# S5 phase of an eight-core decoder step: front reordered, three output places, convolution table moved in two parts

## Chip, cores and metric

One Trainium2 chip, all eight of its cores, one launch. Every core runs the same program on its own share of the work and none waits for another. The metric is the device time of the slowest core in microseconds: 1150.4 us before (median of three runs, 1150.03 to 1152.27).

## What is computed

One inference step of a two-layer decoder. The first layer is an S5 diagonal state-space mixer with a gated output, the second a dilated sliding-window attention; each is followed by a squared-ReLU MLP. The change touches only the S5 mixer, whose core is, cut down:

```python
xr = einsum('ntgc,gpc->ntgp', ug, bbr); xi = einsum('ntgc,gpc->ntgp', ug, bbi)
_, _, hr, hi = lax.associative_scan(combine, (a_r, a_i, xr, xi), axis=1)
y = einsum('ntgp,gcp->ntgc', hr, c_re) - einsum('ntgp,gcp->ntgc', hi, c_im)
y = gelu(y.reshape(n, t, D_MODEL) + d_skip * uf)
```

`ug` is the RMS-normed input in 64 groups of 16 channels, each with 64 complex states; there are 1024 prompt positions and 8 samples of 4 new positions. All of it is float32.

## The kernel before

The program has two blocks with a barrier between them: the S5 phase (`s5_phase`, to 179.4 us of the profiled span) and the layers, which the change leaves alone. The five engines have instruction streams written out by hand; semaphores (`f.<name>`) are the only order between them, and each engine runs its own stream strictly in order. SP issues most transfers.

The S5 phase cuts the 1024 positions into 128 chunks of L = 8. Its steps, in the order of the data:

1. **Front.** DVE makes powers of the state matrix (`pw`, signal `pw_made`) and the input matrix `bb` (L720 to L722, from `braw`, which POOL first multiplies by the gain at L481). DVE's `make_e` (L736) makes the matrix E in eight pieces, PE turns each (`turn_e`, L837), ACT keeps it (`keep_e`). Beside this ACT squares the input in four quarters (`square`, L544), PE adds the squares up over channels (`sums`, L825, a 128x128 block matrix as the stationary operand), ACT takes the root (`root`) and DVE makes the inverse norms (`root_sums`, signal `r_kept`), with which DVE scales three quarters of the input and POOL the fourth (L767, L490).
2. **Increments.** PE multiplies E with the input (`increments`, L856, eight pieces of 16), ACT keeps each piece with three copies (`keep_increments`, L561 to L563, signal `inc_kept`). Between pieces ACT also spreads `bb` into the block matrix BBLK (`spread_b`, L593, signal `params`), which POOL must have zeroed (L495, signal `b_zero`).
3. **Convolution table.** W, the output matrix times powers, is made by `make_w` (L339 to L341), pieces 0 and 1 on DVE, 2 and 3 on POOL. PE makes the table K from BBLK, W and DGM (L886 to L893, four parts, signal `k_done`; it waits for `params`, all eight `inc_kept`, `dgm_made` and W), ACT keeps it (L608, `k_kept`), SP writes it to DRAM (L458, `k_written`), and 16 fetches (`copy_t`, L318; eight on SP, eight on ACT) bring it back as the block-triangular table T (signal `t_in`).
4. **Scan.** DVE (23 of 32 state columns) and POOL (9) run eight steps of a segment scan (`scan_step`, L350 to L354), then DVE carries the ends over (`carry`), and `moved` says that the starts are in place. POOL must have made the small power tables (signal `lf_made`, L505 to L520) before its scan, as its stream stands.
5. **Samples.** PE adds the samples' outputs (L924, L931, the latter with T), ACT applies gelu (L619), PE turns the rows (L944), ACT keeps them (L623, signal `ys_kept`).
6. **Outputs**, eight pieces k of 128 channels. `take_u(k)` multiplies the input with T (L909), `take_states(k)` adds the states times W (L957), ACT applies gelu (`gelu`, L633), PE turns the result (`turn_y`, L280), ACT writes the rounded part into XH (`high`, L644 and L649, with a blend from DVE at L813 in between), DVE the rest into XL (`low`, L797). PSUM has four pairs of banks; piece k has the pair `k % 4`, so pieces 3 and 7 lie in banks 6 and 7, which also hold the scratch of the state correction. Before `take_states(k)` the states of piece k must be corrected (`fix`, eight DVE or POOL instructions; DVE pieces 0 to 3, POOL 4 to 7). The order is written out: PE does `take_u` 0 to 2 after the samples, `take_u(3)` after all of DVE's corrections; ACT does `high(0)` only after `take_u(3)` (`t_read`), as XH lies over T.

## Time and profile before

| | us |
|---|---|
| median of three runs | 1150.4 |
| the profiled execution, its own time | 1161.6 |
| its span (core 6, the slowest of 1131.2 to 1159.5) | 1159.5 |
| of it the S5 phase, to the first instruction of the layers | 179.4 |
| PE busy over the span | 1031.6 (89%) |
| DVE busy over the span | 823.6 (71%) |
| ACT, POOL busy | 478.8 (41%), 389.2 (34%) |

A row of the timeline gives the start, the busy time, the engine, the line of the kernel, the operation with the tiles it writes and reads, the shape, and the count; what stands in brackets is how long the engine was idle just before and what ended that. On PE each float32 matmul appears as two records, so "x32" in L825, L856, L909 or L957 is 16 instructions; a turn (L837, L280) appears once.

### The profile page before, as it was taken

Reading aid. Unit: us, or ns where it says so; the run is one execution under the profiler, and the core shown is the slowest. Engines: PE = TensorE matmul, PEld = TensorE weight load, DVE = VectorE, ACT = ScalarE, POOL = GpSimd, SP = SyncE. Lnnn points to the kernel's source line nnn. Section 1 sums busy time; section 2 is a strip of 40 time slices with the busy share of each in tenths; the row PEclk is TensorE's granted clock in tenths of the full one; section 3 lists DMA queues with packets and bytes.
Section 4 is the critical chain, followed back from the end, with each engine's and each line's share of the span. In section 5 each row is a group of like instructions: output and inputs, shape, how many; then the busy total and the mean of one; then the engine's idle time right before and its main releaser. Section 6 shows DMA issues by size and latency. Waiting matters only on the chain.

```text
span 1159.5 us, 20021 instructions; the slowest of 8 cores (1131.2 to 1159.5 us)
## 1 busy us (share of the span) xinstructions
PE 1031.6 (89%) x8310; PEld 993.7 (86%) x8310; DVE 823.6 (71%) x1174; ACT 478.8 (41%) x690; POOL 389.2 (34%) x309
## 2 busy tenths in 40 slices
PE   4694698999877989999999999899989999899996
PEld 4684588999877989898989898899987887899996
DVE  8888743235679896979787889675346565689775
ACT  4270153223543445353535353554202233466653
POOL 5596820002468455554647362152100000000000
PEclk9885687899989999999999999999997999999998
DMA  6007113122121222121222222311493220587740
GB/s 202 1 17 176 43 37 115 69 74 74 37 73 37 73 74 75 71 102 49 106 73 73 73 74 73 132 49 62 144 310 146 81 103 38 184 291 251 255 146 24
DMA packets 19673, 118.44 MB, mean 102 GB/s; under 512 B 3040, under 2 KB 4960, under 8 KB 6528
## 3 DMA queue, kind: packets, MB, share of 16 engines
q1 hardware_dynamic: 17328, 109.60, 27.7%
q0 software_dynamic: 1104, 6.52, 1.7%
q10 hardware_dynamic: 1152, 1.05, 0.5%
q8 instruction: 66, 1.08, 0.4%
q14 instruction: 23, 0.19, 0.1%
HBM read 114.48 MB, written 2.68 MB: 101 GB/s over the span
## 4 chain that ended last, share of the span: by engine, by line
PE 55%; DVE 14%; issue 8%; DMA 4%; ACT 2%; POOL 2%; DVEq 0%; POOLq 0%; ACTq 0%
PE PS L2670 9%; PE PS L2375 5%; PE PS L2378 5%; PE PS L2376 5%; PE PS L2671 4%; PE PS L2425 4%; DVE WL L1919 3%; PE PS L2426 3%; PE PS L2427 3%; DVE H L1996 3%; DMA SMASK<-c_smask 3%; PE PS L2545 3%; DVE BOP L1980 2%; PE PS L2587 2%; PE PS L2627 2%
## 5 line engine op out<-in xcount | busy, mean ns | idle before, releaser
L2425 PE MATMUL PS<-XBH,WH 128*128 128x322 f32 x448 | 141.7, 316 | 13.1 <-DVE HR L1976 7.8
L2407 PE MATMUL PS<-BOP,WH 128*128 128x322 f32 x392 | 127.0, 324 | 29.1 <-DVE H L1996 24.0
L2426 PE MATMUL PS<-XBL,WH 128*128 128x322 f32 x448 | 140.7, 314 | 0.0
L2427 PE MATMUL PS<-XBH,WL 128*128 128x322 f32 x448 | 140.4, 313 | 0.0
L2409 PE MATMUL PS<-BOP,WL 128*128 128x322 f32 x392 | 124.9, 319 | 0.0
L2408 PE MATMUL PS<-BOP,WH 128*128 128x322 f32 x392 | 124.7, 318 | 0.0
L2407 PEld LDWEIGHTS PS<-BOP,WH 128*128 128x128 f32 x392 | 76.8, 196 | 35.3 <-issue 35.3
L1919 DVE TENSOR_TENSOR WL<-RAW,WH 128x1024 fp32r<-128x1024 f32 x60 | 96.7, 1615 | 7.8 <-ACT WH L1608 7.8
L2425 PEld LDWEIGHTS PS<-XBH,WH 128*128 128x128 f32 x448 | 85.9, 192 | 14.8 <-DVE WL L1919 8.8
L2375 PE MATMUL PS<-XH,WH 128*128 128x322 f32 x288 | 90.7, 321 | 3.4 <-PEq L2720 3.4
L2376 PE MATMUL PS<-XL,WH 128*128 128x322 f32 x288 | 90.6, 320 | 0.0
L1608 ACT ACTIVATE WH<-RAW 128x1024 fp32r<-128x1024 f32 x60 | 63.0, 1050 | 60.2 <-PE PS L2409 38.8
L1468 POOL TENSOR_TENSOR S<-RAW 128x1024 f32<-128x1024 f32 x15 | 39.5, 2634 | 140.7 <-DMA RAW<-w_split 113.8
L2426 PEld LDWEIGHTS PS<-XBL,WH 128*128 128x128 f32 x448 | 86.4, 193 | 0.0
L2427 PEld LDWEIGHTS PS<-XBH,WL 128*128 128x128 f32 x448 | 86.0, 192 | 0.0
L2408 PEld LDWEIGHTS PS<-BOP,WH 128*128 128x128 f32 x392 | 77.0, 197 | 0.0
L2409 PEld LDWEIGHTS PS<-BOP,WL 128*128 128x128 f32 x392 | 76.9, 196 | 0.0
L1919 DVE TENSOR_TENSOR WL<-S,WH 128x1024 fp32r<-128x1024 f32 x45 | 64.8, 1441 | 8.7 <-ACT WH L1608 8.7
L2670 PE MATMUL PS<-XMX,PIECE 128*128 128x328 f32 x256 | 67.9, 351 | 1.2 <-DVE XMX L2265 1.2
L2378 PE MATMUL PS<-XH,WL 128*128 128x322 f32 x288 | 68.4, 320 | 0.0
L2670 PE MATMUL PS<-HIDX,PIECE 128*128 128x328 f32 x256 | 67.5, 350 | 0.0
L1608 ACT ACTIVATE WH<-S 128x1024 fp32r<-128x1024 f32 x45 | 47.3, 1051 | 36.9 <-PE PS L2427 16.4
(425 smaller groups left out, 2843.4 us busy)
## 6 DMA issues: line engine op xcount, KB each, us to landing
RAW<-w_split SPq DMA_DIRECT2D x46, 1024.0 KB, 4.9
RAW<-w_whole SPq DMA_DIRECT2D x26, 1024.0 KB, 6.7
RING<-w_whole SPq DMA_DIRECT2D x22, 1024.0 KB, 5.8
U<-x_turned SPq DMA_DIRECT2D x4, 1040.0 KB, 13.5
H<-x_cols SPq DMA_DIRECT2D x1, 2576.0 KB, 10.8
MASK<-c_mask POOLq DMA_DIRECT2D x1, 1728.0 KB, 16.2
KC<-cache_k POOLq DMA_DIRECT2D x1, 1152.0 KB, 22.0
VCACHE<-cache_v POOLq DMA_DIRECT2D x1, 1152.0 KB, 27.6
```

Of the source, the lines that this page charges most:

```text
L1608: copy(quarter(s.wh, i), weights(c, kind)[p], ACT.Copy).then_inc(s.w_hi, 1)
L1919: tt(quarter(s.wl, i), weights(c, kind)[p], f32(quarter(s.wh, i)), ALU.subtract).then_inc(s.w_lo, 1)
L2375: mm(out, wh, xh[:, k, c], start=(k == 0), stop=False)
L2376: mm(out, wh, xl[:, k, c], start=False, stop=False)
L2378: ins = mm(out, wl, xh[:, k, c], start=False, stop=(k == kn - 1))
L2407: mm(out, wh[:, at], bh[:, k], start=(k == 0 and p not in ONTO[DOWN]), stop=False, skip_group_check=True)
L2408: mm(out, wh[:, at], bl[:, k], start=False, stop=False, skip_group_check=True)
L2409: ins = mm(out, wl[:, at], bh[:, k], start=False, stop=(k == 1), skip_group_check=True)
L2425: mm(out, wh[:, at], bh[:, k], start=(k == 0 and p not in ONTO[UP]), stop=False, skip_group_check=True)
L2426: mm(out, wh[:, at], bl[:, k], start=False, stop=False, skip_group_check=True)
L2427: ins = mm(out, wl[:, at], bh[:, k], start=False, stop=(k == KT // 2 - 1), skip_group_check=True)
L2670: mm(z_wide(z), w[:, 0, k % KT], x[:, k].rearrange("p a n -> p (a n)"), start=(k == first), stop=False)
```

## The change

Front. POOL's product of `braw` and the gain goes to DVE, with the gain copied into PSUM by ACT, and the factors `z` are kept in PSUM. The sums of squares use a 32-column stationary operand, so that four matmuls write four 32-row strips side by side, and one more matmul (`norms`) adds the strips up after ACT has copied them (`keep_parts`). The inverse norms are taken before the sixth piece of E instead of before the fourth. POOL makes its second piece of W and zeroes BBLK after the small power tables instead of before them; ACT spreads `bb` after the fifth and the seventh piece of the increments instead of after the first and third.

Table. K is laid out in two parts (pieces 0 to 2 and 3 to 7). Each is written to DRAM and fetched on its own: part 0 as soon as two of the four table parts are kept, with all its eight fetches on SP, part 1 with four on SP and four on ACT. PE does `take_u(2)` and the samples of pieces 0 to 2 while part 1 is still to come, and turns the sample rows between `take_u(0)` and `take_u(1)`.

Outputs. Piece k has the pair `k % 3`, so banks 6 and 7 stay scratch, and `take_u(k)` waits for `low(k - 3)`. DVE corrects the even pieces, POOL the odd ones, and DVE's corrections of pieces 4 and 6 stand between its first `low` steps. `high(0)` no longer waits for T; `high(5)` waits for the last `take_u`.

```diff
-KROW = KT // 2 * GC
-T_IN = 16 * 2 * L
-FIX_DVE = 4
+T_PARTS = (3, 5)
+T_ROW = [n * GC for n in T_PARTS]
+T_OFF = 0, L * T_ROW[0]
+T_IN = 16 * L
+FIX_DVE, FIX_POOL = range(0, KT, 2), range(1, KT, 2)
+SLOTS = 3
...
+        self.g_ps = m.ps[:, 5, :].rearrange("p (q c) -> p q c", c=GC)
+        self.z_ps = m.ps[:, 7, 0:2 * NQ].rearrange("p (i q) -> p i q", i=2)
...
-        bank = 2 * (k % 4)
+        bank = 2 * (k % SLOTS)
...
     # SP
-        sp.wait_ge(f.k_kept, 4)
-        sp.dma_start(kd.rearrange("x c b n -> (x c) b n"), s.ksb[:].rearrange("p b t m c -> p b (t m c)")).then_inc(f.k_written, 16)
-        sp.wait_ge(f.t_zero, 4)
-        sp.wait_ge(f.k_written, 16)
-        for t in range(0, L, 2):
-            copy_t(sp, t)
+        for b in range(2):
+            sp.wait_ge(f.k_kept, 2 * b + 2)
+            part = slice(T_OFF[b], T_OFF[b] + L * T_ROW[b])
+            sp.dma_start(kd.rearrange("x c n -> (x c) n")[:, part], s.kall[:, part]).then_inc(f.k_written, 16)
+            sp.wait_ge(f.t_zero, 2 * b + 2)
+            sp.wait_ge(f.k_written, 16 * b + 16)
+            for t in range(0, L, b + 1):
+                copy_t(sp, b, t)
...
     # POOL
-        pool.wait_ge(f.b_in, 32)
-        for i in range(2):
-            gb = nc.gpsimd.tensor_tensor(s.braw[:, i], s.braw[:, i], s.gb[:], ALU.mult)
-        gb.then_inc(f.gb_made, 1)
...
         nc.gpsimd.tensor_tensor(x_groups(3), x_groups(3), bc(s.rsb[:], 1, 16), ALU.mult).then_inc(f.u_pool, 1)
-        make_w(nc.gpsimd.tensor_tensor, step, 3, s.wap, s.wbp, f.w_pool)
-        pool.wait_ge(f.w_pool, 2)
-
-        pool.wait_ge(f.et_turned, 8)
-        nc.gpsimd.memset(s.bblk[:], 0.0).then_inc(f.b_zero, 1)
...
         ins.then_inc(f.lf_made, 1)
+        make_w(nc.gpsimd.tensor_tensor, step, 3, s.wap, s.wbp, f.w_pool)
+        pool.wait_ge(f.w_pool, 2)
+
+        pool.wait_ge(f.et_turned, 8)
+        nc.gpsimd.memset(s.bblk[:], 0.0).then_inc(f.b_zero, 1)
...
     # ACT
-        square(0)
+        act.wait_ge(f.b_in, 32)
+        nc.scalar.activation(s.g_ps, s.gb[:], ACT.Copy).then_inc(f.g_kept, 1)
...
-        for k in range(1, 4):
+        for k in range(3):
             square(k)
         keep_e(0)
+        square(3)
+        keep_e(1)
+        keep_parts()
+        keep_e(2)
         root()
-        keep_e(1)
-        for ch in range(2, 8):
+        for ch in range(3, 8):
             keep_e(ch)
...
             keep_increments(c)
-            if c in (0, 2):
-                spread_b(c // 2)
+            if c in (4, 6):
+                spread_b(c // 2 - 2)
...
         def high(k):
             act.wait_ge(f.y_turned, k + 1)
+            if k == 5:
+                act.wait_ge(f.t_read, 1)
...
-        for k in range(3):
-            gelu(k)
-        act.wait_ge(f.t_read, 1)
+        gelu(0)
+        gelu(1)
         high(0)
+        gelu(2)
         high(1)
-        for k in range(3, KT):
-            gelu(k)
-            high(k - 1)
-            if k == 5:
-                ahead.high(act)
+        for k in range(2, 5):
+            high(k)
+            gelu(k + 1)
+        gelu(6)
+        high(5)
+        ahead.high(act)
+        high(6)
+        gelu(7)
         high(KT - 1)
...
     # DVE
-            if ch == 3:
+            if ch == 5:
                 root_sums()
...
+        correct(0)
+        correct(1)
+        take_low(0)
+        correct(2)
+        take_low(1)
+        correct(3)
+        for k in range(2, KT):
+            take_low(k)
...
     # PE
-            for j in range(16):
-                mm = nc.tensor.matmul(s.sum_ps, s.blk[:], s.sqx[:, k % 2, j], start=(k == 0 and j == 0), stop=(k == 3 and j == 15))
+            for j in range(4):
+                for x in range(4):
+                    mm = nc.tensor.matmul(s.part_ps[32 * x:32 * x + 32], s.blk[:, 0:32], s.sqx[:, k % 2, 4 * j + x],
+                                          start=(k == 0 and j == 0), stop=(k == 3 and j == 3))
...
-        for k in range(3):
-            sums(k)
+        sums(0)
+        sums(1)
         turn_e(0)
+        sums(2)
+        turn_e(1)
         sums(3)
-        for ch in range(1, 8):
+        turn_e(2)
+        norms()
+        for ch in range(3, 8):
             turn_e(ch)
...
-            if k == 3:
-                pe.wait_ge(f.corrected, FIX_DVE)
-            elif k > 3:
-                pe.wait_ge(f.x_lo, k - 3)
+            if k >= SLOTS:
+                pe.wait_ge(f.x_lo, k - SLOTS + 1)
...
-        pe.wait_ge(f.t_in, T_IN)
+        pe.wait_ge(f.k_kept, 4)
+        pe.wait_ge(f.t_in[0], T_IN)
+        take_u(2)
         for k in range(KT):
+            if k == T_PARTS[0]:
+                pe.wait_ge(f.t_in[1], T_IN)
...
-        for k in range(3):
-            take_u(k)
+        take_u(0)
         pe.wait_ge(f.ys_rows, 2)
...
         mm.then_inc(f.ys_turned, 1)
+        take_u(1)
...
         f.turn_y(pe, 1)
+        take_u(3)
         f.turn_y(pe, 2)
-        take_u(3)
```

How the change moves instructions, engine by engine:

POOL, from the scaling of its quarter of the input (U, at L490 before and L502 after) on. WAP, WBP and W are `make_w`, BBLK the block matrix, DGR to DGM the diagonal part of the table, PT, SCR, LS and LF the small power tables. Before:

```order
L490 TENSOR_TENSOR U_144<-U_144,RSB 128x2080
L339 TENSOR_TENSOR WAP<-PW,CRI 128x1024
L340 TENSOR_TENSOR WBP<-PW,CRI 128x1024
L341 TENSOR_TENSOR W<-WAP,WBP 128x8x128
L339 TENSOR_TENSOR WAP<-PW,CRI 128x1024
L340 TENSOR_TENSOR WBP<-PW,CRI 128x1024
L341 TENSOR_TENSOR W<-WAP,WBP 128x8x128
L495 MEMSET BBLK 128x2048
L498 TENSOR_TENSOR DGR<-DGR 32x32
```

And now, at the end of the small tables:

```order
L527 TENSOR_SCALAR LF<-LS 128x32
L353 TENSOR_TENSOR WAP<-PW,CRI 128x1024
L354 TENSOR_TENSOR WBP<-PW,CRI 128x1024
L355 TENSOR_TENSOR W<-WAP,WBP 128x8x128
L353 TENSOR_TENSOR WAP<-PW,CRI 128x1024
L354 TENSOR_TENSOR WBP<-PW,CRI 128x1024
L355 TENSOR_TENSOR W<-WAP,WBP 128x8x128
L533 MEMSET BBLK 128x2048
L364 TENSOR_TENSOR XTMP<-LAM,XS 128x2x144 x2
```

Six products and the zeroing went from ahead of the 50-odd small instructions to behind them, directly ahead of the scan (L364).

ACT, in the increments (XS and SX are kept increments, BBLK<-BB is `spread_b`), now:

```order
L578 ACTIVATE XS<-PS 128x2x4x112 [waits s5_inc_done]
L579 ACTIVATE XS<-PS 128x2x4x16
L580 ACTIVATE SX<-PS 128x2x4
L614 ACTIVATE BBLK<-BB 64x64x16 [waits s5_b_zero]
L578 ACTIVATE XS<-PS 128x2x4x112 [waits s5_inc_done]
L579 ACTIVATE XS<-PS 128x2x4x16
L580 ACTIVATE SX<-PS 128x2x4
```

The first three rows are the fifth piece, the last three the sixth; before, the same `spread_b` stood between the first and the second piece.

DVE, at the first outputs (L447 to L450 is half a correction, FIRST<-AB the blend of `take_low`, XL its `low`), now:

```order
L850 TENSOR_TENSOR FIRST<-AB 128x96 [waits s5_sided,s5_corrected]
L831 TENSOR_TENSOR XL<-GS,XH 128x4 [waits s5_x_hi]
L831 TENSOR_TENSOR XL<-PS,XH 128x3x4x16 x2
L831 TENSOR_TENSOR XL<-PS,XH 128x2x5x16
L831 TENSOR_TENSOR XL<-FIRST,XH 128x96
L447 TENSOR_TENSOR PS<-XS,PS 128x420
L448 TENSOR_TENSOR XS<-XS,PS 128x7x4x15 [waits s5_step_v]
L449 TENSOR_TENSOR PS<-XS,PS 128x420 [waits s5_step_v]
L450 TENSOR_TENSOR XS<-XS,PS 128x7x4x15 [waits s5_step_v]
```

Before, all four corrections stood in one run ahead of the first blend; now the third and the fourth stand behind the first and the second `low`.

## Rows read from the trace of the kernel before

**Rows 1.** Windows, core 6, the S5 phase in stages; columns are named in the first line.

```profile
core 6: us, PE busy (x) PEld busy (x) DVE busy (x) ACT busy (x) POOL busy (x), PEclk, DMA share, GB/s
...
76.42:85.17 8.75, 8.72 (x323) 7.49 (x324) 8.45 (x11) 8.46 (x8) 8.23 (x36) 0.81 0.01 4
85.17:105.84 20.67, 3.96 (x259) 2.62 (x257) 17.58 (x19) 0.00 (x0) 19.18 (x27) 0.59 0.73 141
105.84:129.43 23.59, 14.10 (x432) 13.42 (x432) 17.18 (x41) 2.57 (x4) 10.11 (x12) 0.64 0.48 162
129.43:179.39 49.96, 42.96 (x400) 39.47 (x400) 28.54 (x73) 21.87 (x73) 21.24 (x23) 0.73 0.07 22
```

**Rows 2.** Timeline, the front: DVE and POOL side by side.

```profile
7.48 1.25 DVE L708 TENSOR_TENSOR SCR<-SCR 128x32 f32<-128x32 f32 x1
...
12.48 2.40 POOL L339 TENSOR_TENSOR WAP<-PW,CRI 128x1024 f32<-128x1024 f32 x1 [2.49 <-DVE PW L376]
12.92 2.52 DVE L721 TENSOR_TENSOR PB<-BRAW,SCR 128x512 f32<-128x512 f32 x1
...
21.40 4.88 DVE L736 TENSOR_TENSOR ET<-PS,BB 128x512 f32<-128x512 f32 x8
```

**Rows 3.** Timeline, norms and increments of the front.

```profile
17.27 1.94 ACT L544 ACTIVATE SQX<-U 128x2080 f32<-128x2080 f32 x1 [1.26 <-DMA U<-x_turned]
...
36.57 4.24 POOL L490 TENSOR_TENSOR U<-U,RSB 128x2080 f32<-128x2080 f32 x1 [9.59 <-issue]
36.69 6.78 DVE L767 TENSOR_TENSOR U<-U,PS 128x2080 f32<-128x2080 f32 x3
...
45.92 5.70 PE L837 MATMUL PS<-IDENT,ET 128*128 128x128 f32 x32 [8.85 <-DVE ET L736]
```

**Rows 4.** Timeline, POOL and DVE from 51 to 85 us.

```profile
51.40 2.37 POOL L341 TENSOR_TENSOR W<-WAP,WBP 128x1024 f32<-128x1024 f32 x1
...
59.04 1.81 POOL L495 MEMSET BBLK<- 128x2048 f32 x1 [5.27 <-PE PS L837]
...
71.78 1.23 DVE L341 TENSOR_TENSOR W<-WA,WB 128x1024 f32<-128x1024 f32 x1
71.82 1.30 POOL L370 TENSOR_TENSOR SCR<-PT 128x32 f32<-128x32 f32 x1
...
73.20 0.25 POOL L375 TENSOR_TENSOR PT<-SCR 128x32 f32<-128x32 f32 x1
...
84.97 1.31 POOL L350 TENSOR_TENSOR XTMP<-LAM,XS 128x288 f32<-128x288 f32 x2
```

**Rows 5.** Timeline, the convolution table: kept, written, fetched, used.

```profile
80.62 0.38 ACT L608 ACTIVATE KSB<-PS 128x256 f32<-128x256 f32 x1
...
89.47 7.95 SPq L318 DMA_DIRECT2D T<-k_dram  x8
...
105.84 3.64 PE L931 MATMUL PS<-T,U 128*32 128x64 f32 x128 [15.91 <-DMA T<-k_dram]
```

**Rows 6.** Timeline, from the samples to the first output.

```profile
109.59 1.28 ACT L619 ACT_TABLE_LOAD   x1 [24.44 <-PE PS L931]
...
116.80 1.05 PE L944 MATMUL PS<-IDENT,YSR 32*32 32x32 f32 x94
...
123.65 0.69 DVE L807 COPY PS<-PT 128x512 f32<-128x512 f32 x1 [4.26 <-ACT GS L623]
...
129.43 3.79 PE L957 MATMUL PS<-W,XS 64*128 64x128 f32 x32 [6.12 <-DVE XS L436]
```

**Rows 7.** Timeline, two output pieces in the steady part.

```profile
157.29 0.58 ACT L644 ACTIVATE AB<-PS,SIDE 128x96 f32<-128x96 f32 x2
...
159.61 2.43 PE L957 MATMUL PS<-W,XS 64*128 64x128 f32 x32
159.64 0.25 DVE L797 TENSOR_TENSOR XL<-FIRST,XH 128x96 fp32r<-128x96 f32 x1
...
165.37 2.43 PE L957 MATMUL PS<-W,XS 64*128 64x128 f32 x32
```

More of the change, by code:

```diff
@@ L156, in __init__ @@
         self.e = at("E", [128, NQ, 2, 128], F32, EY_AT)
-        self.t = at("T", [128, 2, 8, L, KT // 2, GC], F32, EY_AT)
+        t = at("T", [128, 8 * L * KT * GC], F32, EY_AT)
+        self.t_zero = t[:].rearrange("p (b n) -> p b n", b=4)
+        self.t = [t[:, 8 * off:8 * off + 8 * L * row].rearrange("p (x t m c) -> p x t m c", x=8, t=L, c=GC)
+                  for off, row in zip(T_OFF, T_ROW)]
         self.y1 = at("Y1", [128, 3, L, 128], F32, H_AT + 20640)
@@ L164, in __init__ @@
         self.bblk = at("BBLK", [128, NQ, 2, 32], F32, H_AT + 12288)
-        self.ksb = at("KSB", [128, 2, L, KT // 2, GC], F32, RAW_AT + 8192)
+        self.kall = at("KSB", [128, L * KT * GC], F32, RAW_AT + 8192)
+        self.ksb = [self.kall[:, off:off + L * row].rearrange("p (t m c) -> p t m c", t=L, c=GC) for off, row in zip(T_OFF, T_ROW)]
         self.ysr = at("YSR", [128, KT, TS, 32], F32, RAW_AT)
@@ L219, in t_of @@
     def t_of(self, g, n=L):
-        return self.t[:, g // 32, g % 8, 0:n, g // 8 % 4, :]
+        part, at = divmod(g // 8, T_PARTS[0]) if g // 8 < T_PARTS[0] else (1, g // 8 - T_PARTS[0])
+        return self.t[part][:, g % 8, 0:n, at, :]
     def u2v(self):
@@ L531, in _ @@
         pool.wait_ge(f.moved, 1)
-        pool.wait_ge(f.k_written, 16)
-        for k in range(FIX_DVE, KT):
+        pool.wait_ge(f.k_written, 32)
+        for n, k in enumerate(FIX_POOL):
             fix(nc.gpsimd.tensor_tensor, step, k, s.pt, s.fix_tmp[:]).then_inc(f.corrected_pool, 1)
-            pool.wait_ge(f.corrected_pool, k - FIX_DVE + 1)
+            pool.wait_ge(f.corrected_pool, n + 1)
     @block.scalar
@@ L544, in square, with keep_parts @@
             nc.scalar.activation(s.sqx[:, k % 2], x_groups(k), ACT.Square).then_inc(f.squared, 1)
+        def keep_parts():
+            act.wait_ge(f.summed, 4)
+            nc.scalar.activation(s.parts[:], s.part_ps, ACT.Copy).then_inc(f.parts_kept, 1)
         def root():
-            act.wait_ge(f.summed, 4)
+            act.wait_ge(f.norms, 1)
             nc.scalar.activation(s.rt[:, 0], s.sum_ps, ACT.Sqrt, bias=m.eps[:], scale=1.0 / D).then_inc(f.root, 1)
@@ L603, in _ @@
         for b in range(4):
-            zeros = s.t[:, b // 2, 4 * (b % 2):4 * (b % 2) + 4].rearrange("p x t m c -> p (x t m c)")
+            zeros = s.t_zero[:, b]
             nc.scalar.activation(zeros, bc(s.u2[:, G * UC], 1, zeros.shape[1]), ACT.Copy).then_inc(f.t_zero, 1)
             act.wait_ge(f.k_done, b + 1)
-            nc.scalar.activation(s.ksb[:, b // 2, :, 2 * (b % 2):2 * (b % 2) + 2, :].rearrange("p t m c -> p m t c"),
-                                 ps[:, 4 + b % 2, 0:256].rearrange("p (m t c) -> p m t c", m=2, c=GC), ACT.Copy).then_inc(f.k_kept, 1)
+            kept = ps[:, 4 + b % 2, 0:256].rearrange("p (m t c) -> p m t c", m=2, c=GC)
+            if b == 1:
+                nc.scalar.activation(s.ksb[0][:, :, 2, :], kept[:, 0], ACT.Copy)
+                nc.scalar.activation(s.ksb[1][:, :, 0, :], kept[:, 1], ACT.Copy).then_inc(f.k_kept, 1)
+            else:
+                part, at = (1, 2 * b - T_PARTS[0]) if b else (0, 0)
+                nc.scalar.activation(s.ksb[part][:, :, at:at + 2, :].rearrange("p t m c -> p m t c"), kept, ACT.Copy).then_inc(f.k_kept, 1)
         act.wait_ge(f.t_zero, 4)
-        act.wait_ge(f.k_written, 16)
+        act.wait_ge(f.k_written, 32)
         for t in range(1, L, 2):
-            copy_t(act, t)
+            copy_t(act, 1, t)
         act.wait_ge(f.params, 2)
@@ L714, in _ @@
         power_sums(nc.vector.tensor_tensor, step, s.pw, 1, 4, scr).then_inc(f.pw_made, 1)
-        zr, zi = bc(S(13), 2, GC), bc(S(14), 2, GC)
+        zr, zi = (bc(s.z_ps[:, i], 2, GC) for i in range(2))
         qa, qb = s.qa_ps, s.pb[:, 0:512].rearrange("p (q c) -> p q c", c=GC)
-        dve.wait_ge(f.gb_made, 1)
+        dve.wait_ge(f.g_kept, 1)
+        for i in range(2):
+            ins = nc.vector.tensor_tensor(s.braw[:, i], s.braw[:, i], s.g_ps, ALU.mult)
+        step(ins)
         for i, (x, y, op) in enumerate(((0, 1, ALU.subtract), (1, 0, ALU.add))):
@@ L807, in _, with correct, take_low @@
         step(nc.vector.tensor_copy(s.pt_ps, s.pt[:]))
-        for k in range(FIX_DVE):
-            fix(nc.vector.tensor_tensor, step, k, s.pt_ps, s.fix_ps).then_inc(f.corrected, 1)
-            dve.wait_ge(f.corrected, k + 1)
-        for k in range(KT):
+        def correct(n):
+            fix(nc.vector.tensor_tensor, step, FIX_DVE[n], s.pt_ps, s.fix_ps).then_inc(f.corrected, 1)
+            dve.wait_ge(f.corrected, n + 1)
+        def take_low(k):
             dve.wait_ge(f.sided, k + 1)
```

53 lines of the change are left out of this document (30 added, 23 removed).

## Prediction

> **What bounds the kernel now.** I read the windows by stage first. The change lies in the S5 phase, which ends at 179.39 of 1159.5 us; the layers behind the barrier keep their instructions, so the end moves by what the end of this phase moves, on every core. [rows 1] show that no engine bounds the phase: from 85.17 to 105.84 us PE is busy 3.96 of 20.67 us at a granted clock of 0.59 while DMA has a share of 0.73, and only in the outputs (129.43 to 179.39) is PE near full, 42.96 of 49.96 us. So I followed who waits last. The table K starts at 76.42 and is kept at 85.17 [rows 1]; its fetch ends at 105.84, after PE had idled 15.91 us for it [rows 5]; samples, gelu, row turn, DVE's copy of the tables at 123.65 and the first correction lead to the first states at 129.43 [rows 6]; then PE goes at 165.37 - 159.61 = 5.76 us per piece [rows 7]. The chain has four legs: to the start of K, K to T, T to the first output, outputs. I price the change leg by leg.
>
> **Leg 1, to the start of K (76.42 before).** Without POOL's gain product two small DVE operations lose their wait: the one at 7.48 took 1.25 us for 32 elements [rows 2] and a second like it follows. That gives about 2.1 us. The input matrix then is eight 512-element products with an operand in PSUM, one per 4.88/8 = 0.61 us [rows 2], some 5.4 us in place of some 9 us from about 12.3 (one such product ahead of the row at 12.92) to 21.40, where a single one took 2.52 us beside POOL's 2.40 us [rows 2]; ACT's copy of the gain has its inputs in time. So E starts at about 15.7 instead of 21.40. Most of this is lost again, as the second square cannot start before its quarter lands, 17.27 [rows 3]: squared 19.2, first turn done about 22.5, then squares and turns alternate. The cheaper sums of PE I cost at nothing here: ACT's squares, 1.94 us each [rows 3], and their landing cover them. I get the inverse norms at about 34 instead of 36.6.
>
> From there DVE scales (6.78 us [rows 3]) and has three pieces of E left instead of five, at 8 x 0.61/2 = 2.44 us each. One of them waits for a turn at the low clock (32 turns took 5.70 us [rows 3]). E is all turned at about 51.5; before, POOL's zeroing, which waits for the last turn, began at 59.04 [rows 4]: 7.5 us sooner. PE and ACT would have kept all increments by about 69, against 76.42.
>
> They will not, because of POOL. POOL scales its quarter from 34 to 38.3 (4.24 us [rows 3]), then does the small tables. In the trace of before these lie from 60.8 (zeroing begins at 59.04, 1.81 us) to 84.97, and the part from 73.20 on, where DVE is idle or reads PSUM, took 11.77 us; a 32-element operation takes 0.25 us there and 1.30 us beside DVE's `make_w` of 1.23 us [rows 4]. The part before 73.20 is 12.4 us long and would be some 3.1 us alone. So alone all small tables are about 15 us: 38.3 to 53.3. But DVE's own `make_w` begins at about 50.4. About 12 to 14 small operations are then left, and each gets through once per DVE operation, as [rows 4] show: the tables end near 64, not 53. Then come POOL's six products, 13 us (36.57 + 4.24 = 40.8 [rows 3] to 51.40 + 2.37 = 53.8 [rows 4]), and the zeroing, 1.8 us: BBLK is zero at about **79** (before 60.8). From below, no disturbance at all, it is 68; from above 81. I take 79, since the rows have exactly these two instruction kinds side by side. ACT's stream stands behind them: the fifth `keep_increments` is done at about 62, then `spread_b(0)` holds ACT until 79. After it come, each once: spread 1.05, two kept pieces 1.2 each, spread 1.05, the last piece, for which PE had to wait too: K starts at about 85, **+8.5 us**.
>
> The Trainium skill, "SBUF — State Buffer", section "Who interferes with whom", says that a DVE instruction with two SBUF inputs and a GpSimd instruction that reads SBUF exclude each other for the whole instruction, whichever is first. It counts against this change: the new place puts POOL's tables and products beside DVE's `make_w`, where the old one had the products beside E, which reads PSUM. If instead the two ran side by side undisturbed, BBLK would be zero at 68 and the sum below would be about 12 us less.
>
> **Leg 2, K to T (29.4 us before).** K to the second kept part: 81.0 - 76.42 = 4.6 [rows 5]. Write 0: 4.0 (before 85.17 to 89.47 for the whole). Part 0 has 3/8 of the bytes: of the 16.4 us of the fetch [rows 5] about 2.4 are start and landing, the rest in proportion, 7.6; but its eight issues all stand on SP, and eight took 7.95 us there [rows 5], and the second write is queued behind them: 8. Write 1: 4.3. Part 1: 2.4 + 14 x 5/8 = 11.1. Sum 32.0. If the issues are short (0.45 us each) it is 29. I take 31.5: **+2 us**, the split buys no earlier T. T is whole at about 116.5.
>
> **Leg 3, T to the first output (23.6 us before).** Five of eight sample pieces are left of 3.64 us [rows 5]: 2.3. Table load 1.28 [rows 6] and gelu of 2 x 512 elements, about 1.1: 2.5. Then the row turn no longer waits for three `take_u`. Before, it and ACT's copy took from 116.80 to 123.65, 6.85 us [rows 6], at a clock of 0.64 over the window [rows 1]; now rather at the low level, 7.9. Copy of the tables 0.7, first correction 5.1 (124.34 to 129.43 [rows 6]). Sum 18.5: **-5 us**. `take_u(0)` hides behind the gelu, `take_u(1)` behind the correction. SP's load of the residual, issued after T as before, is needed only for `high(0)`, 9 us after the first states. The scan has slack here: DVE's runs 85 to 112, the carry to about 124, the row turn ends at 127. First states: about 135, +5.5.
>
> **Leg 4, the outputs (49.96 us before).** Write F for the first correction's end. DVE: second correction to F + 5, `low(0)` F + 11.9 (`low` ends 2.6 us after `high` begins [rows 7]), third correction F + 16.9, `low(1)` F + 18.9, fourth correction F + 23.9. ACT's `high(2)` waits for DVE's blend, which stands behind the fourth correction, and `gelu(3)` stands behind `high(2)`: ready at F + 25.6, though its states are done at F + 19. PE loses 4 to 6 us there, about what the missing wait for T and the missing halt at `take_u(3)` had given. At the end `high(5)` waits for the last `take_u`, and `ahead.high` (1.96 us), `high(6)` and only then `gelu(7)` follow: some 2 us more tail. Added up at 5.76 us per piece the phase ends at F + 53.5: **+4 us**. It could be 0, if DVE is quicker through the pair, or 6.
>
> **Sum.** 8.5 + 2 - 5 + 4 = +9.5 us, the phase ends near 189 instead of 179.4. Made against the profiled execution: 1161.6 to 1171.1. That execution lies 11 us above the median because its slowest core had a lower granted clock, which the front hardly feels; on the median of 1150.4 it is **1159.9**.
>
> **Rivals.**
> - A, faster: the POOL chain is not held up. Its price hangs on one number, when BBLK is zero. At 68, ACT waits 6 us instead of 17 and K starts near 73.5, -3 us; leg 2 is +1, as PE idles less; so -3 + 1 - 5 + 4 = -3 us: 1147.4. It decides if BBLK is zero before about 70, where the sum crosses no change. For it: the front frees DVE and POOL 7 us sooner, and three of four legs could be overpriced by a microsecond. Against: 1.30 us for 32 elements [rows 4].
> - B, no change: the hold-up is half as long (BBLK at 73) and the split fetch gives 2 to 3 us as its issues are short: within 2.3 us of 1150.4.
> - C, slower still: PE idles from about 63 to 80 and again during both fetches, so K, samples and row turn run at 1.2 GHz (granted 0.50) where before they had 0.81 [rows 1]. K's matmuls of 8.7 us then become up to 12, the row turn 10: +14 us, 1164.5.
>
> **How the numbers follow.** This kernel's measurement tells about 0.2%, 2.3 us, from no change. The case of the sum has 0.60, C 0.10, A 0.19, B 0.11. The predicted time is the likeliest, 1159.9. Its own range, from the bounds of the legs (leg 2 at -0.5, leg 4 at 0, BBLK at 77; or BBLK at 81 with C's half), is 1153 to 1164. For 8 in 10 the range reaches to A's time below and C's above: 1147 to 1165. Faster 0.19, same 0.11, slower 0.70.
>
> **What would show it.** The zeroing of BBLK starts between 75 and 80 us of the slowest core's span and ACT is idle before the first spread for over 10 us; a 32-element table operation beside DVE's `make_w` takes 1.2 us or more. The second write starts some 8 us after the first fetch. The row turn begins within 6 us of T's landing. ACT's fourth gelu starts over 4 us after its states. The phase ends near 189. Wrong if BBLK is zero before 70, or if the phase ends before 179.

## The result and the profile after

The changed kernel takes 1181.06 us (median of six runs, 1173.49 to 1187.37) against 1150.38 for the kernel before: 1.0243 times as long, 95% interval 1.0211 to 1.0275, some 28 us. The ratio leaves out the execution of 1187.37 us, in which four cores ran at a lower clock than the others. The forecast was 1159.9, 9.5 us slower, with a range of 1147 to 1165; the measured time lies above it.

The S5 phase ends where SP issues the layers' first weight load. In the source view of that line, core 5 before and then after (shortest, median and longest issue in ns, then first and last start in us):

```profile
L1411 SPq DMA_DIRECT2D RAW<-w_split x44: 327/328/422, 170.0 to 781.9; - x44
```

```profile
L1468 SPq DMA_DIRECT2D RAW<-w_split x44: 327/328/421, 194.4 to 808.6; - x44
```

Over all eight cores it ends at 173.3 us on the mean before (170.0 to 179.4) and at 192.7 after (188.8 to 195.1): 19.4 us later. The layers behind it, span less this start, take 971.1 and 969.7 us on the mean. So the loss shown in these two traces lies in the phase.

The windows of its four legs, first on core 7 after, the slowest, then on core 5 before (columns as in [rows 1]):

```profile
0.00:87.87 87.87, 40.53 (x515) 37.33 (x516) 60.70 (x118) 34.41 (x53) 64.06 (x83) 0.83 0.22 67
87.87:121.50 33.63, 18.11 (x645) 15.37 (x645) 32.34 (x45) 8.61 (x9) 13.53 (x19) 0.70 0.55 88
121.50:141.20 19.70, 12.05 (x368) 11.18 (x368) 10.85 (x26) 2.57 (x4) 12.92 (x14) 0.67 0.61 193
141.20:195.13 53.93, 39.99 (x400) 36.90 (x400) 28.47 (x73) 22.14 (x73) 17.46 (x19) 0.78 0.06 20
```

```profile
0.00:73.30 73.30, 47.03 (x512) 45.50 (x513) 62.85 (x116) 33.76 (x51) 49.43 (x37) 0.93 0.26 80
73.30:102.00 28.70, 12.72 (x581) 10.47 (x581) 26.02 (x29) 8.60 (x8) 26.68 (x63) 0.72 0.52 103
102.00:123.70 21.70, 12.18 (x432) 11.64 (x432) 17.14 (x40) 2.57 (x4) 8.40 (x11) 0.74 0.49 176
123.70:170.10 46.40, 35.22 (x401) 32.34 (x401) 29.27 (x73) 21.78 (x74) 25.18 (x27) 0.94 0.07 24
```

The windows of core 5 are what the forecast lacked. It worked from core 6, [rows 1], whose outputs took 49.96 us at a granted clock of 0.73; core 5 took 46.40 at 0.94. Core 6 was the slowest core of one execution; its phase ended 6 us behind the mean. After, all cores end the phase within 6.3 us of each other.

Leg 1 in the timeline of core 7 after (start, busy, engine, line):

```profile
61.76 1.26 POOL L527 TENSOR_SCALAR LF<-LS 128x32 f32<-128x32 f32 x1
62.90 1.22 DVE L353 TENSOR_TENSOR WA<-PW,CRI 128x1024 f32<-128x1024 f32 x1
62.98 3.03 POOL L353 TENSOR_TENSOR WAP<-PW,CRI 128x1024 f32<-128x1024 f32 x1
64.04 3.05 DVE L354 TENSOR_TENSOR WB<-PW,CRI 128x1024 f32<-128x1024 f32 x1
...
67.12 2.93 DVE L355 TENSOR_TENSOR W<-WA,WB 128x1024 f32<-128x1024 f32 x1
69.05 3.20 POOL L355 TENSOR_TENSOR W<-WAP,WBP 128x1024 f32<-128x1024 f32 x1
...
72.33 2.02 POOL L353 TENSOR_TENSOR WAP<-PW,CRI 128x1024 f32<-128x1024 f32 x1
...
78.80 1.80 POOL L533 MEMSET BBLK<- 128x2048 f32 x1
80.64 1.06 ACT L614 ACTIVATE BBLK<-BB 64x1024 f32<-64x1024 f32 x1 [17.94 <-POOL BBLK L533]
...
82.86 3.71 PE L909 MATMUL PS<-U,E 128*64 128x129 f32 x32 [17.85 <-ACT SX L580]
...
87.87 0.42 PE L943 MATMUL PS<-CRI,BBLK 128*32 128x16 f32 x16 [1.29 <-issue]
```

POOL's small tables end at 63.0, its products run to 78.8, and ACT, whose next instruction writes into BBLK, stands for 17.94 us with everything behind it: the last three kept increments, so PE's last increments (idle 17.85 us) and K. POOL's product of 1024 elements takes 3.03 to 3.20 us beside DVE's and 2.02 alone; DVE's takes 2.93 and 3.05 instead of 1.22. The rule of exclusion cited in the prediction (the Trainium skill, "SBUF — State Buffer", "Who interferes with whom") agrees: 1.22 and 2.02 one after the other come to 3.2.

Legs 2 and 3, the same core:

```profile
93.48 0.33 SPq L474 DMA_DIRECT2D k_dram<-KSB  x1
97.41 4.36 SPq L332 DMA_DIRECT2D T<-k_dram  x8
...
101.81 0.44 SPq L474 DMA_DIRECT2D k_dram<-KSB  x1
...
108.28 3.75 PE L964 MATMUL PS<-T,U 128*128 128x128 f32 x16 [4.86 <-DMA T<-k_dram]
108.95 2.44 SPq L332 DMA_DIRECT2D T<-k_dram  x4
...
121.50 2.36 PE L990 MATMUL PS<-T,U 128*32 128x64 f32 x80 [8.39 <-DMA T<-k_dram]
...
126.91 1.12 PE L1001 MATMUL PS<-IDENT,YSR 32*32 32x32 f32 x108
...
134.54 0.53 PE L1001 MATMUL PS<-IDENT,YSR 32*32 32x32 f32 x20 [4.09 <-issue]
135.00 3.78 PE L964 MATMUL PS<-T,U 128*128 128x128 f32 x16
141.20 1.01 PE L1015 MATMUL PS<-W,XS 64*128 64x128 f32 x6 [2.42 <-DVE XS L450]
```

The second write goes out 4.4 us after the first fetch, as the issues are short, but it then needs 7.14 us to the next issue. The first write took 3.93 us, and before, with nothing else under way, the whole table was written in 4.3 us ([rows 5] and [rows 1]: 85.17 to 89.47). The first part needs 10.9 us. T is whole 12.5 us after the second fetch.

Leg 4:

```profile
163.43 0.59 DVE L450 TENSOR_TENSOR XS<-XS,PS 128x420 f32<-128x420 f32 x1
164.06 0.26 DVE L850 TENSOR_TENSOR FIRST<-AB 128x96 f32<-128x96 f32 x1
164.35 0.28 ACT L677 ACTIVATE XH<-FIRST 128x96 fp32r<-128x96 f32 x1 [5.67 <-DVE FIRST L850]
164.54 1.07 ACT L659 ACTIVATE Y<-PS 128x512 f32<-128x512 f32 x2
...
188.60 0.28 ACT L677 ACTIVATE XH<-FIRST 128x96 fp32r<-128x96 f32 x1 [1.32 <-DVE FIRST L850]
188.79 1.07 ACT L659 ACTIVATE Y<-PS 128x512 f32<-128x512 f32 x2
```

ACT's last piece of `high(2)` waits 5.67 us for the blend that stands behind DVE's fourth correction, and `gelu(3)` behind it; `gelu(7)` at the end stands behind `high(6)`. On the mean of the cores the granted clock of this leg was 0.81 (0.79 and 0.83 in two further traces of this kernel), where the kernel before had 0.87 and 0.90 in its two.

### The profile page after: what moved, and what is told of

Same layout as the page of the kernel before. It is cut to its first block, busy times and chain, and to the rows that moved or that the text cites. A ratio compares the mean times of both kernels' runs of the same rounds, so it can differ in the third digit from the quotient of the medians.

```text
span 1171.6 us, 20033 instructions; the slowest of 8 cores (1153.2 to 1171.6 us)
## 1 busy us (share of the span) xinstructions
PE 1021.4 (87%) x8312; PEld 981.1 (84%) x8312; DVE 822.0 (70%) x1176; ACT 480.6 (41%) x693; POOL 387.5 (33%) x307
## 4 chain that ended last, share of the span: by engine, by line
PE 50%; DVE 15%; issue 9%; DMA 4%; POOL 3%; ACT 2%; DVEq 0%; POOLq 0%; ACTq 0%
PE PS L2727 9%; PE PS L2432 5%; PE PS L2435 5%; PE PS L2433 5%; DVE WL L1976 4%; DVE H L2053 4%; PE PS L2728 4%; PE PS L2602 3%; DVE BOP L2037 3%; DMA SMASK<-c_smask 2%; PE PS L2482 2%; PE PS L2483 2%; PE PS L2484 2%; PE PS L2644 2%; DMA RAW<-w_split 2%
## 5 line engine op out<-in xcount | busy, mean ns | idle before, releaser
L2483 PE MATMUL PS<-XBL,WH 128*128 128x322 f32 x448 | 140.3, 313 | 0.0
```

The costliest lines, as they stand in the source:

```text
L2483: mm(out, wh[:, at], bl[:, k], start=False, stop=False, skip_group_check=True)
```

## The experiments

The changed kernel is cut into five parts: the front, POOL's order (with ACT's spreads), the two-part table, the row turn between the first outputs, and the output stage. Edits are shown in short form, against the changed kernel unless said otherwise. All stages below are first starts in the traces, means over eight cores, in us: K, the first output's states, the layers; then the stretches between, and the ratio to the kernel before on the same chip. Rounding can put a difference off by 0.1. Each kernel has one trace; two traces of the kernel before end the phase at 173.3 and 172.0, and their outputs take 47.1 and 46.0 us, so a difference of about 1 us between two runs says nothing. The kernel before took 1156.4 us on the chip of pool_old to front_only, 1160.7 on that of after_again to front_split_turn, 1154.8 on that of fix_old to front_turn_u2, and 1154.2 on the last.

| run | K | output | layers | K to output | output to layers | ratio (95%) |
|---|---|---|---|---|---|---|
| kernel before | 75.2 | 126.2 | 173.3 | 51.0 | 47.1 | 1 |
| changed kernel | 87.4 | 139.4 | 192.7 | 52.0 | 53.3 | 1.0243 (1.0211 to 1.0275) |
| pool_old | 69.0 | 121.0 | 175.3 | 52.0 | 54.2 | 1.0010 (0.9977 to 1.0044) |
| one_part | 87.4 | 140.1 | 191.8 | 52.7 | 51.6 | 1.0135 (1.0091 to 1.0179) |
| outputs_old | 87.9 | 140.3 | 185.9 | 52.4 | 45.6 | 1.0109 (1.0057 to 1.0161) |
| front_only | 68.7 | 122.8 | 169.8 | 54.1 | 47.0 | 0.9955 (0.9919 to 0.9992) |
| after_again | 87.4 | 139.7 | 193.4 | 52.2 | 53.7 | 1.0217 (1.0155 to 1.0278) |
| zero_first | 70.8 | 122.7 | 176.2 | 51.9 | 53.5 | 1.0061 (1.0024 to 1.0098) |
| act_old | 68.9 | 120.8 | 170.7 | 52.0 | 49.9 | 0.9984 (0.9954 to 1.0014) |
| front_split_turn | 68.7 | 120.9 | 167.7 | 52.2 | 46.8 | 0.9964 (0.9926 to 1.0001) |
| fix_old | 68.8 | 120.8 | 171.2 | 52.0 | 50.4 | 0.9969 (0.9943 to 0.9994) |
| front_turn | 68.8 | 121.0 | 166.7 | 52.1 | 45.8 | 0.9960 (0.9939 to 0.9981) |
| front_turn_early | 68.5 | 120.7 | 166.6 | 52.1 | 45.9 | 0.9953 (0.9928 to 0.9977) |
| front_turn_u2 | 68.6 | 120.2 | 166.0 | 51.6 | 45.8 | 0.9945 (0.9925 to 0.9965) |
| before_again | 75.0 | 126.1 | 172.0 | 51.1 | 46.0 | 1.0002 (0.9965 to 1.0040) |
| after_third | 88.2 | 140.7 | 193.4 | 52.5 | 52.7 | 1.0200 (1.0153 to 1.0246) |
| before_zero_ten | 94.8 | 145.4 | 192.2 | 50.6 | 46.8 | 1.0180 (1.0130 to 1.0231) |

**pool_old**, POOL's order undone:

```diff
 u_pool
+make_w(nc.gpsimd.tensor_tensor, step, 3, ...)
+pool.wait_ge(f.et_turned, 8)
+nc.gpsimd.memset(s.bblk[:], 0.0)
 small tables
-make_w(nc.gpsimd.tensor_tensor, step, 3, ...)
-pool.wait_ge(f.et_turned, 8)
-nc.gpsimd.memset(s.bblk[:], 0.0)
...
-if c in (4, 6): spread_b(c // 2 - 2)
+if c in (0, 2): spread_b(c // 2)
```

> The changed kernel with one part undone: GpSimd's last product table and the zeroing of BBLK stand ahead of its small tables again, and ScalarE spreads B behind increments 0 and 2. Theory (the forecast's first leg): K starts at 87.9 us on the slowest core because BBLK is zero only at 80.6; undone, BBLK is zero near 68 to 70, K starts near 79 to 81 and the S5 phase ends 7 to 9 us earlier, at a mean over the cores of some 184 to 186 instead of 192.7; the whole near 1172. Rival (front): the vector engine's own products, held by whatever GpSimd does beside them, set the start of K; then K starts within 2 us of 87.9 and the phase ends above 190.

K starts at 69.0 instead of 87.4, 18.4 us earlier: twice what this theory gave. It had BBLK zero near 68 to 70; it was zero at 54.3 on the mean, and nothing holds ACT any more. Its timeline, slowest core:

```profile
52.36 1.80 POOL L507 MEMSET BBLK<- 128x2048 f32 x1 [0.50 <-PE PS L890]
...
55.23 1.05 ACT L614 ACTIVATE BBLK<-BB 64x1024 f32<-64x1024 f32 x1
...
69.68 0.33 PE L943 MATMUL PS<-CRI,BBLK 128*32 128x16 f32 x16 [1.30 <-issue]
```

The products fit between POOL's part of U and E's last turn, and ACT never stands for BBLK. The theory named the right instruction and priced it too low; the rival fell. This part alone takes the kernel from 1.02 to 1.001, though the two ratios are from different chips.

**zero_first**, one instruction moved:

```diff
 small tables
+pool.wait_ge(f.et_turned, 8)
+nc.gpsimd.memset(s.bblk[:], 0.0)
 make_w(nc.gpsimd.tensor_tensor, step, 3, ...)
-pool.wait_ge(f.et_turned, 8)
-nc.gpsimd.memset(s.bblk[:], 0.0)
```

> The changed kernel with one instruction of GpSimd moved: BBLK is zeroed behind the small tables and ahead of the last product table instead of behind it. Theory: the place of the zeroing alone sets the start of the increments' keeping and so of K; it moves from 78.4 to about 64, the increments end near 72 instead of 87 and K starts at 72 to 75, the phase ends 12 to 15 us earlier, at a mean of 178 to 181. Rival (the last product table is what K waits for): K's fourth group waits for it, as it ends near 80, so of the 13 us half or less is left and the phase ends at 184 or later.

```profile
62.49 1.80 POOL L530 MEMSET BBLK<- 128x2048 f32 x1
64.32 1.06 ACT L613 ACTIVATE BBLK<-BB 64x1024 f32<-64x1024 f32 x1 [2.06 <-POOL BBLK L530]
...
71.41 0.32 PE L942 MATMUL PS<-CRI,BBLK 128*32 128x16 f32 x16 [1.29 <-issue]
...
78.68 0.32 PE L942 MATMUL PS<-CRI,BBLK 128*32 128x16 f32 x16 [0.79 <-POOL W L355]
```

ACT waits 2.06 us instead of 17.94 and K starts at 70.8, sooner than the 72 to 75 of the theory: 16.6 of the 18.4 us hang on where the zeroing stands, not on where the products stand. K's fourth group does meet POOL's last product, and waits 0.79 us for it.

**front_only**, the other four parts undone:

> The kernel before with the front alone: B's gains by the vector engine, sums over strips with one more product for the norms, norms and the multiplication of x at the sixth chunk; GpSimd's order, the one-part table and the outputs are the old ones. Theory: the vector engine's front is some 7 us shorter (E turned at 51.5 instead of 59.0), so K starts earlier than 76.4 on the slowest core, by 3 to 7 us, and the time is below 1150.4, near 1145. Rival (GpSimd becomes the bound): its u product comes after the norms at 34 to 42 us, its last product table then runs beside the vector engine's own, BBLK is zero near 70 and K starts within 2 us of before: the time is within 3 us of 1150.4.

K starts 6.5 us earlier than before and the time falls by 0.45% (0.08 to 0.81), about the 5 us of the theory; the rival fell. The layers start only 3.5 us earlier, since K to the first output grows from 51.0 to 54.1. No run isolates these 3 us, but the traces place a good part of them. In front_only PE stands still in the first `take_u`, between its 12th and 13th record, on all eight cores, 0.8 to 4.3 us and 2.3 on the mean, for something that the profile does not name ("issue"); the kernel before has no such stop in either of its traces, and stands 0.6 us longer in the row turn. Core 1 of front_only and core 5 of before:

```profile
102.89 1.60 PE L953 MATMUL PS<-T,U 128*128 128x128 f32 x12
108.81 5.92 PE L953 MATMUL PS<-T,U 128*128 128x128 f32 x36 [4.32 <-issue]
```

```profile
105.57 5.88 PE L909 MATMUL PS<-T,U 128*128 128x128 f32 x48
```

front_turn, below, has the same stop (2.2 us on the mean) and still takes 2 of the 3 us back by moving the row turn.

**one_part**, the table in one write and sixteen fetches:

```diff
-for b in range(2): wait k_kept 2b+2; write part b; wait; fetch part b
+wait k_kept 4; write all; wait; fetch both parts for each t
...
-take_u(2) ahead of the samples
+take_u(2) behind take_u(1)
```

> The changed kernel with the table written once, behind the last of its four products, and fetched by sixteen transfers from two queues; the third place is filled last of the three. Theory: the split is about even on the clock of this stretch (from K's start to the table's arrival 33.6 us after the split, 29.4 in the kernel before), so one part brings the table whole some 3 to 4 us earlier after K's start, gives back 3 us of products behind the row turn that the split had taken from the wait, and the phase ends within 2 us of 192.7. Rival (the split is the loss): 4 us or more earlier. Rival (the split helps): the phase ends at 195 or later.

The phase ends 0.9 us earlier and K to the first output is 0.7 us longer: in the traces the split is even, as the theory said, but by other terms. T is whole 30.1 us after K's start instead of 32.7, 2.6 us sooner (3 to 4 expected), and from there to the first output it takes 22.6 instead of 19.3; in that stretch one_part stands 2.6 us in the first `take_u`, as front_only does, where the changed kernel loses 0.1, and 0.9 us less in the row turn. The ratio, 1.0135, leaves more room: its interval reaches 1.0179, those of the changed kernel go from 1.0153 to 1.0278 on three other chips, and on this chip the changed kernel was not run. That the split costs a few us is not excluded.

**outputs_old**, four places and all old orders of the outputs:

> The changed kernel with the output stage undone: four places, all four corrections of the vector engine in a row, tiles 4 to 7 corrected by GpSimd, ScalarE's and TensorE's old order; the row turn stays between the first outputs, and the sixth upper part waits for the last table product. Theory (the forecast's fourth leg): the new order costs 4 us between the first output and the layers (53.9 against 50.0 us), so the phase ends 3 to 5 us earlier, at a mean of 188 to 190. Rival (the order is even, the clock of TensorE made the 4 us): within 1.5 us of 192.7.

First output to layers: 45.6 instead of 53.3 us, 7.7 us where 3 to 5 were expected. Two further runs take the stage apart, both on POOL's old order.

**act_old** has ACT's old order alone:

```diff
-gelu(0) gelu(1) high(0) gelu(2) high(1) high(2) gelu(3) high(3) gelu(4) high(4) gelu(5) gelu(6) high(5) ahead high(6) gelu(7)
+gelu(0) gelu(1) gelu(2) high(0) high(1) gelu(3) high(2) gelu(4) high(3) gelu(5) high(4) ahead gelu(6) high(5) gelu(7) high(6)
```

> The changed kernel with GpSimd's old order, and of the outputs ScalarE's old order alone (each GELU ahead of the upper part of the tile before); three places, the row turn between and the interleaved corrections stay. Against the same without ScalarE's order (first output to layers 54.3 us, against 47.1 in the kernel before). Theory (the forecast's fourth leg): the GELU of the fourth tile and of the last wait behind upper parts that wait for the vector engine, so ScalarE's old order gives back 4 to 6 us: 48 to 50 us. Rival (three places are what costs): the fourth product then waits for the low part all the same, and the stretch stays at 53 to 55 us.

54.2 becomes 49.9: 4.3 us are ACT's order.

**fix_old** adds the old order of the corrections, so that of the output stage the three places are left, with PE's `take_u(3)` one turn sooner (against act_old):

```diff
-FIX_DVE, FIX_POOL = range(0, KT, 2), range(1, KT, 2)
+FIX_DVE, FIX_POOL = range(0, KT // 2), range(KT // 2, KT)
...
-correct(0) correct(1) take_low(0) correct(2) take_low(1) correct(3)
+correct(0) correct(1) correct(2) correct(3) take_low(0) take_low(1)
```

> The kernel of act_old with the corrections in their old order as well: the vector engine corrects tiles 0 to 3 in a row ahead of the first blend, GpSimd tiles 4 to 7; three places stay. First output to layers was 50.0 us (mean of the cores) in act_old and 45.6 to 46.8 with the whole old output stage. Theory A (three places cost the rest): it stays at 49 to 51, or grows, as the fourth product now waits for a low part behind all four corrections. Theory B (the interleaved corrections cost it): it falls to 47 or less.

It stays at 50.4: theory A. The order of the corrections costs nothing, the three places cost 3.6 us on these means (50.4 against 46.8 in front_split_turn). The means hide something: in pool_old, act_old and front_split_turn cores 4 to 7 had a granted clock of 0.71 to 0.76 in the outputs, cores 0 to 3 of 0.79 to 0.92, and fix_old 0.84 to 0.90 on all eight. On cores 0 to 3 alone the stretch takes 52.8 us in pool_old, 48.7 in act_old, 50.0 in fix_old and 44.7 in front_split_turn: ACT's order 4.1 us, the three places 5.3, and the change's order of the corrections gives back 1.3, close to what two runs of one kernel differ by. PE at the fourth `take_u`, in fix_old on its slowest core, and in outputs_old, with a fourth place, on core 1:

```profile
140.42 3.78 PE L956 MATMUL PS<-T,U 128*128 128x128 f32 x16 [3.35 <-DVE XL L827]
```

```profile
153.32 2.05 PE L958 MATMUL PS<-T,U 128*128 128x128 f32 x16 [0.71 <-DVE XS L450]
```

With three places PE waits 3.35 us for DVE's low part of tile 0, and runs the next 16 matmul records in 3.78 us instead of 2.05, together some 4 to 5 us more. On core 1 of fix_old the wait is 4.79 us.

**front_split_turn**, **front_turn**, **front_turn_early**, **front_turn_u2** look for what is best of the parts. The first keeps the front, the two-part table and the row turn's new place, the second the front and the row turn's place alone. The third puts POOL's work for D and its first copies into its wait for the norms, the fourth also moves `take_u(2)` behind `take_states(0)`.

> The changed kernel with GpSimd's old order and the old output stage, the row turn still between the first outputs: what is left of the change is the front, the two-part table and the row turn. Expected as the sum of the parts, if they add up: K starts at 69, the first output at 121, and 46 us later, at a mean of 167, the layers; 6 us less than the kernel before (173.3), the time 0.5 to 0.7 per cent less. Rival (they do not add up, as the earlier start runs into TensorE's lower clock): the stretch from K to the end takes 101 us as with the front alone, and the phase ends at 170.

> The kernel before with the front and the row turn between the first outputs, nothing else: one-part table, four places, old orders of GpSimd and of the outputs. Against the front alone (K to first output 54.1 us, end at 169.8). Theory: the table stands whole at 98, the rows are turned some 3 to 6 us sooner, and the first output comes near 119 to 120, the layers at 165 to 166. Rival (the scan is what the first output waits for, as GpSimd's small tables now end at 80 and its scan at 102): the states are moved only at 113, so the first output stays at 121 or later and the layers start at 167 to 168.

> front_turn with GpSimd's work for D and the first rows of the carry table (6.6 us of instructions in the run with the old order) moved into the 11 us in which it waits for the norms. Theory: its scan starts at 73 to 74 instead of 80, the states are moved at 108 to 109 instead of 113, and the layers start 2 to 4 us earlier than in front_turn. Rival (the row turn sets the first output): under 1 us.

> front_turn_early with the third output's convolution behind the first output's states instead of ahead of them. Theory: 7.2 us of products behind the row turn outlast the vector engine's first correction (5.6 us with its copies), so the first output comes 1 to 2 us earlier, the layers as much: end near 161 to 163, the time 0.8 to 1 per cent under the kernel before. Rival (the first output waits for the correction): no difference.

The parts add up in front_split_turn (167 expected, 167.7 found); without the split the phase ends at 166.7. Which of the two is better is open, as on cores 0 to 3 alone it is 165.0 with the split and 166.9 without. The row turn's new place gives 2 us to the first output and 3 to the layers (front_only 169.8); of the third one cannot say more, as cores 4 and 5 of front_only had a granted clock of 0.74 and 0.75 in the outputs and front_turn 0.94 or more on all. front_turn came between its two theories (121.0, 166.7). In front_turn_early the states are moved at 112.2 on the mean instead of 114.8, short of the 108 to 109 expected, and the row turn ends at 114.4 in both, so nothing is gained (0.2 us): the rival held. POOL and DVE there, slowest core:

```profile
112.48 0.90 POOL L447 TENSOR_TENSOR FIX<-XS,PT 128x420 f32<-128x420 f32 x1 [12.67 <-DVE XS L829]
```

```profile
115.98 0.69 DVE L832 COPY PS<-PT 128x512 f32<-128x512 f32 x1 [3.58 <-ACT GS L645]
```

DVE waits for GS, that is for the row turn. front_turn_u2 gains 0.6 us of the phase, short of the 1 to 2 expected and within what two traces of one kernel differ by. At 0.9945 (0.9925 to 0.9965) it is 6 us faster than the kernel before; its interval overlaps those of the other three.

**after_again**, **before_again**, **after_third**, **before_zero_ten** ask what lies beyond the phase. The last repeats POOL's zeroing, in the kernel before:

```diff
+for _ in range(10):
+    step(nc.gpsimd.memset(s.bblk[:], 0.0))
 nc.gpsimd.memset(s.bblk[:], 0.0).then_inc(f.b_zero, 1)
```

> The changed kernel as it is, beside the others and on their chip. Theory: the phase ends at a mean over the cores of 192.7 us again, and of the time above the kernel before 19 to 20 us are this phase; the rest, up to 11 us, belongs to the clock of the stages behind it and comes and goes from chip to chip, so the ratio is between 1.015 and 1.027. Rival: what lies beyond the phase is the change's own, and the ratio is 1.024 or more here too.

> The kernel before as it is, beside the changed one and on its chip, so that spans and granted clocks of all its cores are on record. Theory (the time beyond the phase is the chip's): the mean span over the cores is 20 us shorter than the changed kernel's here, as its S5 phase is, and the slowest core stands as far above the mean as in the changed kernel (12 to 14 us). Rival (the change costs clock in the layers): its slowest core stands 5 us or more nearer to the mean, or its layers are shorter on the mean.

> The changed kernel as it is. Theory: ratio 1.015 to 1.020 (17 to 23 us), all of it in the S5 phase. Rival: 1.021 or more, as on the two chips before.

> The kernel before with ten more zeroings of BBLK in GpSimd ahead of the one that counts, 18 us of work in the same place where the changed kernel has its tables and products. Theory (the start of the zeroing is what matters, whatever delays it): BBLK is zero near 79 instead of 61, K starts at 84 to 86 instead of 75.2, the phase ends 9 to 19 us later (GpSimd's small tables and its scan come 18 us later too, which may carry the delay further), and the time rises by what the phase does, within 3 us. Rival (a late K leaves the layers a lower clock): the time rises by 5 us or more beyond the phase.

On one chip, with all cores of all timed runs on record, the mean span over the cores is 1143.5 us before and 1165.9 after, 22.4 more; the phase ends 21.4 later; the slowest core stands 9.4 us above the mean in both. So nothing of note lies beyond the phase there, and the ratio is 1.0200. The delay put into the kernel before made K 19.8 us late (84 to 86 had been expected, but with ACT's spread ahead of the second kept increment seven increments stand behind it, not three), the layers 20.2, the mean span 19.4: 18 us of extra work cost about their own length. POOL's small tables and scan came later with it, so this run does not part the zeroing from them; zero_first does. The first chip's ratio, 28 us, is above that of this one, 23; why stays open. The changed kernel's mean span was 1164.4 us there and 1165.9 here, but its slowest core stood 12.5 us above the mean instead of 9.4, and the kernel before took 1150.4 there and 1154.2 to 1160.7 on the other chips.

## Why the prediction was wrong in size

The direction was right, and so were the places where an engine waits for another; the size was a third of what came. Against the means of the eight cores the four terms of the sum, +8.5, +2, -5 and +4 us, came out as +12.2, +3.9, -2.8 and +6.1: 19.4 us later at the end of the phase instead of 9.5. The rest of the 28 us does not show in the phase of these traces and stays open, as said above.

- **The base of all legs** failed most. The sum compared forecasts for a changed kernel with core 6 of one execution, which ran its phase 6.1 us longer than the mean: 1.3 us to K, 2.0 from K to the first output, 2.8 in the outputs. Of after the forecast was near: phase end 189, measured 192.7 on the mean. The 9.5 us should have read 15.7 by the forecast's own stages. The text knew of the low clock ("on the median"), and still took the difference over unchanged, although the outputs of core 6 show what that clock had cost there, 49.96 against 46.40 us.
- **Leg 1, K at 85, +8.5:** measured 87.4 and +12.2 on the mean. The engines waited for one another in the order forecast. BBLK zero, forecast at 79, came at 80.2 on the mean, the small tables ended at 63.0 for 64; POOL's six products took 15.8 us, not 13, since three stood beside DVE's. Behind the zeroing 7.2 us passed, not 6: PE's last increments ran 3.71 us after their idle. The two halves of the leg were priced apart, increments kept by 69 without POOL's hold-up and K at 85 with it: pool_old has K at 69.0, front_only 6.5 us before the mean of before, and POOL's order costs 18.4 us instead of 16.
- **Leg 2, 31.5 us, +2:** 33.6 on core 7, 32.7 on the mean against 28.8 before. The issues were short (4.36 us, not 8), but the first fetch and the second write, under way together, took longer than their terms: first part 10.9 for 8, write 7.1 for 4.3, second part 12.5 for 11.1. The 2.4 us for start and landing had no row; the shortest fetch after took 4.6 us from issue to landing.
- **Leg 3, 18.5 us, -5:** 19.7 on core 7, 19.3 on the mean against 22.1 before. The row turn took 8.2 us, forecast 7.9 on account of a low clock. What lengthened it was two stops of PE at "issue" (1.14, 4.09), 4.8 us on the mean of the cores against 3.1 in the kernel before.
- **Leg 4, 53.5 us, +4:** 53.9, but +6.1 against the mean before. Both places on ACT were right (5.67 us at `high(2)`, `gelu(7)` behind `high(6)`). That the length came out is in part luck: it was added up at 5.76 us per piece, the pace of core 6, while core 7 after took 4.84 us for a steady piece. Against that stood what the working had no term for, PE's waits for a place (2.25 us at the fifth `take_u`; 3.6 to 5.3 us in the runs that have them alone) and the clock behind its idles (behind the wait at `high(2)` a turn took 1.97 us and the next states 3.48, where later ones take 1.04 and 2.06).
- **Rivals:** A and B fell with BBLK at 80. C's low clock showed ahead of K (0.50), and K took 8.8 us on the mean for 7.6 before, not 12. From K to the first output the granted clock was 0.71 on the mean and 0.72 in the kernel before, so it was no term of its own there. Its cost came in the outputs, where C had none.
- **The range:** leg 2 at -0.5, leg 4 at 0 and BBLK at 77 add up to +1 us, 1151.4, not 1153. The measured time lies beyond the other end.

## What to carry to other kernels

A base is a distribution: where the profiled core is the slowest of eight, take the same legs from the other cores first, and forecast against their mean. Before taking runs apart by a few us, look at each core's granted clock in that stage, and at how far two traces of one kernel differ. An instruction that only clears a buffer can be the most expensive in a queue (here 1.8 us of work, 16.6 us of delay): look at what stands in the queue of the engine that waits for it. When a change has parts, price each against the rest undone; here the front's gain of 6.5 us hid in a loss of 18, and front with the row turn alone was faster than both kernels.
